# Sums of squares of the norms: three pairs of chunks added by GpSimd ahead of TensorE

## The diff under test

GpSimd adds the squares of pairs 1 and 2 onto those of pair 0 (two additions of 128x576), then the two chunks of that sum (one of 128x288). TensorE sums the one folded chunk and the two of pair 3. In norms 1, 3 and 4 the folded chunk is summed ahead of the last unit of the last pair; in norms 0, 2 and 5 after the last unit, or all units, before it. The `sums` calls inside the units are gone. The six folds stand in GpSimd's program where they keep its order: 0 and 1 after the first DMAs, 2 ahead of `odd`, 3 and 4 in `odd` behind the late loads, 5 after `odd`.

```diff
+            def fold(k):
+                for q in (1, 2):
+                    pool.wait_ge(sq_done, 4 * k + 1 * q + 1)
+                    if q == 2:
+                        pool.wait_ge(sq_folded, 3 * k + 1)
+                    pool.tensor_tensor(tmp[:, 0:2, :], tmp[:, 0:2, :], tmp[:, 2 * q:2 * q + 2, :], ALU.add).then_inc(sq_folded, 1)
+                pool.wait_ge(sq_folded, 3 * k + 2)
+                pool.tensor_tensor(tmp[:, 0, :], tmp[:, 0, :], tmp[:, 1, :], ALU.add).then_inc(sq_folded, 1)
...
-            def sums(k, q):
-                pe.wait_ge(sq_done, 4 * k + q + 1)
-                for c in (2 * q, 2 * q + 1):
-                    mm = nc.tensor.matmul(ps[:, SUM_BANK, 0:T], ones[:, :], tmp[:, c, :], start=(c == 0), stop=(c == KD - 1))
-                if q == 3:
-                    mm.then_inc(ms_ready, 1)
+            def folded(k):
+                pe.wait_ge(sq_folded, 3 * k + 3)
+                nc.tensor.matmul(ps[:, SUM_BANK, 0:T], ones[:, :], tmp[:, 0, :], start=True, stop=False)
+
+            def last_pair(k):
+                for c in (6, 7):
+                    pe.wait_ge(sq_done, 4 * k + 4)
+                    mm = nc.tensor.matmul(ps[:, SUM_BANK, 0:T], ones[:, :], tmp[:, c, :], start=False, stop=(c == 7))
+                mm.then_inc(ms_ready, 1)
...
-                        if u == 3 and q > 0 and f < 3:
-                            sums(PAIR_STAGE[f] + 1, q - 1)
+                        if u == 3 and q == 3 and f < 3:
+                            folded(PAIR_STAGE[f] + 1)
...
             def out_stage(first, stage):
                 for q in range(4):
                     pe.wait_ge(xupd_done, 4 * stage + q + 1)
-                    if q >= 2:
-                        sums(stage + 1, q - 2)
                     unit(first + q, q % 2, 4 - 4 * (q % 2), 0, KD, hH, hL, True, True)
```

More of the change, by code:

```diff
@@ L328, in emit @@
         y_ready, hhi_done, h_ready = sem("y_ready"), sem("hhi_done"), sem("h_ready")
+        sq_folded = sem("sq_folded")
         own = sem("dve_own")
@@ L628, in odd @@
                 assert loads[0] == LATE
+                fold(3)
+                fold(4)
                 pool.sem_inc(cre_ready, 8)
@@ L750, in _ @@
                                        a["gmlp_ws"][0, :, t, 0:NT].rearrange("g s -> s g")).then_inc(mix_landed, 16)
+            fold(0)
+            fold(1)
             pool.wait_ge(h_ready, 2 * KD)
@@ L768, in _ @@
             stored[0] = 11
+            fold(2)
             odd()
+            fold(5)
             for t in range(3):
@@ L1948, in turn_ada, with sum_squares @@
                 mm.then_inc(ada_turned, 1)
-            def sums(k, q):
-                pe.wait_ge(sq_done, 4 * k + q + 1)
-                for c in (2 * q, 2 * q + 1):
-                    mm = nc.tensor.matmul(ps[:, SUM_BANK, 0:T], ones[:, :], tmp[:, c, :], start=(c == 0), stop=(c == KD - 1))
-                if q == 3:
-                    mm.then_inc(ms_ready, 1)
-            def sum_squares(k, left):
+            def folded(k):
[6 more added lines that the diff above has]
+                mm.then_inc(ms_ready, 1)
+            def sum_squares(k, whole=False):
                 third = ADA_AFTER_NORM[k]
@@ L1962, in sum_squares @@
                     ada_unit(third, 0, first_ada[third], count[third, 0])
-                for q in left:
-                    sums(k, q)
+                if whole:
+                    folded(k)
+                last_pair(k)
                 if third is not None:
@@ L2082, in even @@
                     pe.wait_ge(xupd_done, 4 + q + 1)
-                    sums(2, q - 2)
                     unit(OUT0 + q, q % 2, 4 - 4 * (q % 2), 0, KD, hH, hL, True, True)
@@ L2533, in _ @@
                     nc.tensor.transpose(ps[:, c % 4, NP_:T], xin[0:NS, 2, c * P:c * P + P], const[0:NS, C_ID:C_ID + NS]).then_inc(x_turned, 1)
-            sum_squares(0, range(4))
+            sum_squares(0, True)
             ffn(0)
-            sum_squares(1, (3,))
+            sum_squares(1)
             pe.wait_ge(mix_landed, MIX_LANDED)
@@ L2551, in _ @@
             even()
-            sum_squares(2, (2, 3))
+            sum_squares(2, True)
             ffn(1)
-            sum_squares(3, (3,))
+            sum_squares(3)
             ffn(2)
-            sum_squares(4, (3,))
+            sum_squares(4)
             pe.wait_ge(late_landed, 16 * LATE)
@@ L2567, in _ @@
             odd()
-            sum_squares(5, (2, 3))
+            sum_squares(5, True)
             ffn(3)
```

## The computation

```python
def rmsnorm(x, g):
    xf = x.astype(jnp.float32)
    y = xf * lax.rsqrt(jnp.mean(xf * xf, axis=-1, keepdims=True) + EPS)
    return y.astype(x.dtype) * g

def modulate(x, g, shift, scale):
    return rmsnorm(x, g) * (1 + scale) + shift

# per layer
xp = ffn_half(xp, norm_g[l, 0], ...)          # norms 0 and 3
hp = modulate(xp, norm_g[l, 1], ...)          # norms 1 and 4, ahead of the mixer
...
xp = ffn_half(xp, norm_g[l, 2], ...)          # norms 2 and 5
```

## Baseline

| what | value |
|---|---|
| median of 3 runs | 1725.7 us (1722.26 to 1725.96) |
| the profiled execution's own time | 1721.22 us |
| its span | 1719.5 us |
| TensorE busy | 1568.5 us, 91% |
| VectorE busy | 874.1 us, 51% |
| ScalarE busy | 703.3 us, 41% |
| GpSimd busy | 211.0 us, 12% |
| chain of waits by engine | TensorE 81%, VectorE 7%, ScalarE 5%, DMA 5% |
| matmul records of the sums (L1954) | 96, median 406 ns |
| GpSimd idle before the two memsets that await a norm (L753, L610) | 308.0 and 56.8 us |

### Its profile

How to read it: one execution, slowest core, us unless ns; L and a number is a source line. 1 busy time by engine, 2 the same in 40 slices (tenths; PEclk the granted TensorE clock), 3 DMA queues, 4 the chain that set the end, 5 groups by cost and what they waited for, 6 DMA issues and landing times.

```text
span 1719.5 us, 32145 instructions
## 1 busy us (share of the span) xinstructions
PE 1568.5 (91%) x12152; PEld 1436.4 (84%) x12152; DVE 874.1 (51%) x1281; ACT 703.3 (41%) x876; POOL 211.0 (12%) x328
## 2 busy tenths in 40 slices
PE   4699999899899999889999799899988777899997
PEld 2499998797799998779999699799976556799996
DVE  0444443678554443354444442577637786544442
ACT  1433333342433333243333323566545785443332
POOL 7000000194020000000000000222230350000000
PEclk9899999999999999989999879899979998899998
DMA  9776668552366668766655542234563473355452
GB/s 272 231 233 222 222 221 263 175 167 89 98 209 222 221 219 262 228 196 220 220 174 160 180 139 94 87 103 124 178 236 110 138 240 104 98 171 168 141 162 95
DMA packets 269005, 304.79 MB, mean 177 GB/s; under 512 B 9945, under 2 KB 257857, under 8 KB 268792
## 3 DMA queue, kind: packets, MB, share of 16 engines
q1 hardware_dynamic: 260304, 274.96, 50.3%
q0 software_dynamic: 8624, 28.77, 5.0%
HBM read 300.51 MB, written 11.92 MB: 182 GB/s over the span
## 4 chain that ended last, share of the span: by engine, by line
PE 81%; DVE 7%; ACT 5%; DMA 5%; issue 1%; SPq 0%; POOL 0%; ACTq 0%; DVEq 0%; POOLq 0%
PE ps L1925 13%; PE ps L1929 12%; PE ps L1926 12%; PE ps L1907 7%; PE ps L1908 7%; PE ps L1909 7%; PE ps L1939 4%; DMA ada<-in_ada_w_dram 2%; PE ps L2167 2%; PE ps L2169 2%; PE ps L2168 2%; DMA raw<-in_ffn_w_dram 2%; PE ps L2145 2%; PE ps L2015 1%; ACT wH L787 1%
## 5 line engine op out<-in xcount | busy, mean ns | idle before, releaser
L1225 DVE TENSOR_TENSOR wL<-raw,wH 128x2048 fp32r<-128x2048 f32 (+2 forms) x176 | 365.5, 2077 | 423.0 <-ACT wH L787 422.9
L787 ACT ACTIVATE wH<-raw 128x2048 fp32r<-128x2048 f32 (+2 forms) x176 | 306.4, 1741 | 629.5 <-PE ps L1929 285.9
L1907 PE MATMUL ps<-hH,wL 128*128 128x288 f32 x848 | 261.6, 309 | 15.1 <-DVE hL L1282 12.7
L1925 PE MATMUL ps<-hL,wH 128*128 128x288 f32 x976 | 268.0, 303 | 1.8 <-DVE hL L1828 1.8
L1926 PE MATMUL ps<-hH,wH 128*128 128x288 f32 x976 | 263.8, 296 | 0.0
L1909 PE MATMUL ps<-hH,wH 128*128 128x288 f32 x848 | 256.5, 302 | 0.0
L1908 PE MATMUL ps<-hL,wH 128*128 128x288 f32 x848 | 256.4, 302 | 0.0
L1925 PEld LDWEIGHTS ps<-hL,wH 128*128 128x128 f32 x976 | 184.5, 189 | 15.9 <-issue 13.6
L1925 PE MATMUL ps<-hidL,wH 128*128 128x288 f32 x704 | 194.4, 303 | 1.1 <-ACT wH L787 1.1
L1926 PE MATMUL ps<-hidH,wH 128*128 128x288 f32 x704 | 190.2, 296 | 0.0
L1926 PEld LDWEIGHTS ps<-hH,wH 128*128 128x128 f32 x976 | 184.4, 189 | 0.2
(11 more groups left out here) (407 smaller groups left out, 2243.3 us busy)
## 6 DMA issues: line engine op xcount, KB each, us to landing
raw<-in_ffn_w_dram SPq DMA_DIRECT2D x88, 1024.0 KB, 5.1
ada<-in_ada_w_dram SPq DMA_DIRECT2D x72, 1024.0 KB, 5.2
raw<-in_ffn_w_dram SPq DMA_DIRECT2D x32, 768.0 KB, 5.0
raw<-in_ffn_w_dram SPq DMA_DIRECT2D x32, 640.0 KB, 5.9
craw<-in_cache_cmp_kv_dram SPq DMA_DIRECT2D x64, 256.0 KB, 3.5
raw<-in_nsa_w_in_dram SPq DMA_DIRECT2D x10, 1024.0 KB, 5.3
raw<-in_even_w_in_dram SPq DMA_DIRECT2D x8, 1024.0 KB, 5.4
kvp<-in_cache_sel_kv_dram POOLq DMA_DIRECT2D x64, 128.0 KB, 3.1
```

What stands on the lines that cost most here:

```text
L787: nc.scalar.activation(wH[parity][:, 0:k * UW], raw[parity][:, 0:k * UW], ACT.Copy).then_inc(hi_done, 1)
L1225: nc.vector.tensor_tensor(wL[parity][:, 0:k * UW], raw[parity][:, 0:k * UW], wH[parity][:, 0:k * UW].bitcast(F32), ALU.subtract).then_inc( ...
L1907: nc.tensor.matmul(o, l_, rhsH, start=first, stop=False)
L1925: nc.tensor.matmul(ps[:, banks + t, 0:T], wH[parity][:, c:c + P], L[:, k, :], start=first and k == k0, stop=False)
```

## On the chip

The edit saved 0.54% of the run time.

The changed kernel took 1716.41 us (median of 5 runs, 1713.39 to 1718.61) where the kernel before took 1725.7 us: a ratio of 0.9946, 95% interval 0.9923 to 0.9968. Set beside it again on the chip of the experiments it took 1716.41 us (7 runs, by chance the same median) where before took 1724.25 us (18 runs), ratio 0.9959 (0.9945 to 0.9974). The forecast was 1717.5 us.

What follows compares the result with a forecast made beforehand. Around the sums TensorE was taken as mostly the bound. Gains of 7.3 (norms 1, 3, 4), 1.9 (norm 5) and 0.3 us (norm 2), at most 9.5 less 1.3, gave 1717.5 us, range 1711 to 1723.5 us.

Steps and rivals of the forecast that it cites:

- Norm 0: Ahead of norm 0: nearly no gain, since sums end at 68.95 us but VectorE is in a split until 69.41 us.
- The price of the sums: Between units in the odd layer's output projection: two chunks cost 0.97 us; a record's 406 ns overstates the price.
- Norm 5: Odd layer's output projection: two pairs between units lost, 1.9 us gained; after its last unit, the last pair's update decides.
- Norm 2: Even layer's output projection: the chain runs through ScalarE's and VectorE's weight splits, so perhaps 0.3 us gained.
- Norms 1, 3 and 4: Inside the FFN's second product: two pairs and one chunk fewer, 2.4 us gained each, 7.3 us together.
- the 1.3 us: Taken off the 9.5 us sum: half a pair's saving stands in the last unit, where next weights may land last.
- The way to a slower end: GpSimd's additions slow VectorE's splits and updates, 2.7 us in six norms, 16 us: about 1734 us; slower by over 0.2%: 0.06.
- the 8.2 us that was forecast: Whole kernel: the expected gain, at most 9.5 us over all norms less 1.3 us for the last unit.

## Looking back

### Why the prediction was right, and where a term of it was off

The main cause is shown: TensorE's sums stood between units of weights on the path, and most of them are gone. The kernel went from 1725.7 to 1716.41 us. With five stand-in products per norm put back and GpSimd's additions kept, the time went back to 1726.47 us, 1.0013 of the kernel before; with the early sums of the kernel before doubled it rose to 1733.48 us, 1.0050.

Norm 0 is the first; norms 1, 3 and 4 follow an FFN's second product, norms 2 and 5 the output projection of the even and of the odd layer. A split is the making of a weight's high and low part on ScalarE and VectorE.

- The price of the sums, 0.97 us for two chunks, held. In the odd layer's output projection units stand 6.40, 7.36 and 8.34 us apart with no, one and two pairs' sums between them; in the FFN's second product without modulation loads two groups of units stand 17.64, 18.55 and 19.47 us apart. The 406 ns of a record, four of them 1.6 us, would have made the forecast gain two thirds larger.
- Norm 5 was forecast at 1.9 us and gave 1.86 and 1.88 us in the two traces of the changed kernel.
- Norm 0 was forecast at nearly nothing, and so it was: its sums end at 67.36 us, and VectorE's split of the first weights, which stands ahead of their reading, at 70.54 us.
- Norm 2 was forecast at a gain of 0.3 us, and lost 0.41 us. That the splits on ScalarE and VectorE bound it was right. But GpSimd's last addition there runs into VectorE's last split, which took 2.70 us instead of 2.29; with the additions taken out, it took 2.29 and the stretch was as before (20.46 against 20.47 us). The forecast had called the additions hidden, and here one of them is not. Ahead of norm 5 the same collision, 2.71 us, costs 0.1 us at most (25.70 and 25.68 us against 25.61 without the additions).
- Norms 1, 3 and 4 were mis-sized: 2.4 us each, 7.3 us together, less 1.3 us for all of them. They gave 1.0 to 2.1, 1.0 to 1.8 and 1.2 to 3.0 us over three traces without the early sums (two of the changed kernel and one with the additions taken out), 5.0 us together in the mean of the three. The additions don't explain what is missing, since with them taken out norms 3 and 4 gave 1.8 and 1.5 us. The traces show three other things.
  - The saving in the last unit was nothing ahead of norms 3 and 4, as the 1.3 us allowed for. The load that ends the stretch is issued without waiting for the sum in front of that unit (ahead of norm 3, behind TensorE's modulation products, which stand before this sum). There TensorE's wait behind its last products grew in all three traces from 5.32 to 5.78 us, by about the price of the one chunk.
  - Ahead of norm 4 the two pairs between earlier units did give their price, 1.9 us in each of the three traces. But then SyncE issues two other loads and the next stage's weights land, which took 15.07 us before and 15.75, 13.94 and 15.53 us without the early sums. That is where 1.2, 3.0 and 1.5 us come from, and the 3.0 is in part luck.
  - Ahead of norm 1 the granted clock fell at the last four records of sums, which cost 0.3 and 1.05 us in the two traces of the changed kernel and nothing in the one without the additions. Besides, ahead of norms 1 and 3 TensorE waits longer for fresh splits (in the second FFN's second product 0.8 to 1.0 us, 0.6 before).

  No run changed the loads or the clock, so that these are the causes is argued from traces, not shown.
- The way to a slower end, additions that slow VectorE by as long as they last, 16 us, did not come about. VectorE's busy time rose from 874.1 to 876.8 us in one trace and to 874.3 us in another, and what the path lost for certain is the 0.41 us ahead of norm 2 and up to 0.1 us ahead of norm 5.
- GpSimd's additions were reckoned at 1.1 us and 0.55 us from one of 128x896 whose second operand repeats a column; they took 1.43 and 0.80 us. TensorE did not wait for them: ahead of norm 5 the fold is over at 1471.55 us and its sum starts at 1473.36. But the size may be what let them collide ahead of norm 2. By an estimate, additions of the reckoned lengths, begun at the measured 458.26 us, would have ended at 459.98 us, just ahead of the split at 460.02; they ended at 460.57.

The gain of the stretches, 5.8 and 7.2 us in the two traces of the changed kernel, is near the 8.2 us that was forecast; the medians differ by 9.3 and 7.8 us, and the intervals of the two comparisons reach from 4.5 to 13.3 us, so they don't tell these apart.

### What to carry to other kernels

Price an instruction that stands between others by how much farther apart its neighbours start, not by its record's length: 406 ns records cost 0.23 to 0.25 us each here. Then ask at each place what ends last: where the next weights' split ends it, as ahead of norms 0 and 2, fewer sums give nothing; and where a load ends it, work taken from behind what releases that load gives nothing either, as in front of the last unit ahead of norms 3 and 4. Work moved to an idle engine is free only where it doesn't meet another engine's long instruction on the path, so look at which instruction runs beside it.

### What the runs showed of the hardware

GpSimd and VectorE can hold each other up when both work on SBUF, in either direction, and that shows in single instructions. In the changed kernel, ahead of norm 4 (timeline):

```profile
951.53 1.44 POOL L615 TENSOR_TENSOR tmp<-tmp 128x576 f32<-128x576 f32 x1 [16.20 <-ACT tmp L845]
952.87 1.76 DVE L1243 TENSOR_TENSOR wL<-raw,wH 128x1536 fp32r<-128x1536 f32 x1 [2.24 <-ACT wH L805]
953.05 2.25 POOL L617 TENSOR_TENSOR tmp<-tmp 128x288 f32<-128x288 f32 x1
```

The addition of 128x288 takes 0.80 us elsewhere; begun 0.18 us after VectorE's split, it takes 2.25 us and ends 0.67 us after the split does, which isn't slowed (1.76 us). Begun 0.25 us before a split, as ahead of norm 2, the addition keeps its 0.80 us and the split grows by 0.41 us, from 2.29 to 2.70 us. A second trace of the changed kernel has both again (2.23 and 2.70 us). So in these cases the one that begins second is held up. The Trainium skill's page "SBUF — State Buffer" says in its section "SBUF: two separate sides" that the two engines share a pair of ports as an exclusive lock, which whoever starts first has for the whole instruction, also where VectorE has two inputs in SBUF and GpSimd reads SBUF. These two cases agree with it to within 0.14 us: by an estimate from the rows, a full wait for the first would make the addition 2.38 us and the growth of the split 0.55 us.

An addition of two full float32 operands on GpSimd grew by 0.63 us from 288 to 576 columns (0.80 to 1.43 us), 2.2 ns a column, where the one with a repeated column took 1.70 us for 896, 1.9 ns a column. The Trainium skill's page "GPSIMD Engine Reference" gives about 2.6 cycles at 1.2 GHz for an element with two inputs, in the section "Elementwise — side-by-side cycle accounting". That comes to an estimated 2.2 ns, and the folds agree with it.
